# A gathered expert layer: the last two gathers split, the closing sum and norm in two halves of PSUM

**Trace summary.** How to read it: one execution, slowest core, us unless ns; L and a number is a source line. 1 busy time by engine, 2 the same in 40 slices (tenths; PEclk the granted TensorE clock), 3 DMA queues, 4 the chain that set the end, 5 groups by cost and what they waited for, 6 DMA issues and landing times.

```text
span 313.0 us, 2590 instructions; the slowest of 8 cores (311.1 to 313.0 us)
## 1 busy us (share of the span) xinstructions
PE 208.0 (66%) x867; PEld 85.6 (27%) x867; DVE 172.5 (55%) x445; ACT 50.6 (16%) x145; POOL 82.1 (26%) x84
## 2 busy tenths in 40 slices
PE   8699999999887367645606735632745766565761
PEld 8388448586754221101001101000100110101010
DVE  2483000740375298864698745598865555555544
ACT  1443000660120321100211100012100000000020
POOL 0101100400006302864212852220764232321000
PEclk9579999999999655985555995555895555555555
DMA  7999999980745999999999999999999999999941
GB/s 200 310 329 330 342 331 316 328 305 0 242 163 150 270 330 334 310 312 334 337 341 336 342 316 347 338 344 334 341 329 318 345 338 334 332 339 342 333 159 34
DMA packets 11845, 92.46 MB, mean 295 GB/s; under 512 B 1332, under 2 KB 1460, under 8 KB 2232
## 3 DMA queue, kind: packets, MB, share of 16 engines
q0 software_dynamic: 9216, 67.11, 64.1%
q1 hardware_dynamic: 2388, 24.82, 24.4%
q10 hardware_dynamic: 228, 0.36, 0.5%
HBM read 92.03 MB, written 0.26 MB: 295 GB/s over the span
## 4 chain that ended last, share of the span: by engine, by line
DMA 32%; PE 32%; DVE 17%; POOL 7%; issue 6%; another core or an unknown queue 3%; ACT 1%; POOLq 0%; DVEq 0%
DMA w_place<-in_experts,expert 32%; POOL w_place L1044 7%; PE psum L608 7%; PE psum L394 7%; PE psum L401 6%; PE psum L531 2%; PE psum L407 2%; PE psum L443 2%; DVE o_place L882 1%; PE psum L384 1%; PE psum L575 1%; DVE o_place L905 1%; DVE o_place L907 1%; DVE key_of L908 1%
## 5 line engine op out<-in xcount | busy, mean ns | idle before, releaser
L608 PE MATMUL psum<-w_place,diag 128*64 128x512 f32 x256 | 106.3, 934 | 84.5 <-DVE diag L954 84.5
L1044 POOL DMA_INDIRECT w_place<-in_experts,expert x64 | 74.6, 1165 | 147.9 <-PE psum L608 107.2
L944 DVE SCALAR_TENSOR_TENSOR o_place<-w_place,x 128x1024 f32<-128x1024 f32 x64 | 78.3, 1223 | 45.6 <-DMA w_place<-in_experts,expert 45.5
L608 PEld LDWEIGHTS psum<-w_place,diag 128*64 128x64 f32 x256 | 17.0, 184 | 173.7 <-DVE diag L954 173.7
L706 ACT ACTIVATE active<-hidden 128x1 f32<-128x1 f32 x64 | 13.0, 203 | 152.1 <-DVE o_place L944 152.1
L954 DVE TENSOR_SCALAR diag<-ident,active,gate 128x64 f32<-128x64 f32 x64 | 27.9, 436 | 17.4 <-ACT active L706 17.4
L394 PE MATMUL psum<-w_place,x_place 128*128 128x256 f32 (+1 forms) x80 | 21.0, 420 | 0.0
L401 PE MATMUL psum<-x_place,w_place 128*128 128x128 f32 (+1 forms) x80 | 19.7, 403 | 0.0
L394 PEld LDWEIGHTS psum<-w_place,x_place 128*128 128x128 f32 x80 | 15.9, 203 | 4.1 <-issue 0.2
L575 PE MATMUL psum<-q_place,o_place 128*64 128x256 f32 x128 | 14.3, 380 | 0.5 <-DVE o_place L872 0.5
L401 PEld LDWEIGHTS psum<-x_place,w_place 128*128 128x128 f32 x80 | 11.4, 191 | 7.3 <-issue 7.3
(11 more groups left out here) (143 smaller groups left out, 172.3 us busy)
## 6 DMA issues: line engine op xcount, KB each, us to landing
q_place<-in_wq SPq DMA_DIRECT2D x4, 2048.0 KB, 47.8
o_place<-in_w_out SPq DMA_DIRECT2D x1, 4096.0 KB, 45.4
w_place<-in_w_in SPq DMA_DIRECT2D x1, 3072.0 KB, 24.4
w_place<-in_w_in SPq DMA_DIRECT2D x2, 1536.0 KB, 31.6
q_place<-in_x_rolled SPq DMA_DIRECT2D x4, 512.0 KB, 9.0
w_place<-in_w_in SPq DMA_DIRECT2D x2, 1024.0 KB, 12.5
x_place<-in_keys SPq DMA_DIRECT2D x1, 1024.0 KB, 6.0
w_place<-in_experts,expert POOLq DMA_INDIRECT x64, 20.2
```

The source lines that it names most:

```text
L608: last = nc.tensor.matmul(y_ps[CHUNK * half:CHUNK * (half + 1), :], diag[:, s % DIAGS, :], ring[:, s % RING, D + half * 512:D + (half + 1) ...
L944: nc.vector.scalar_tensor_tensor(out=products[:, s % 2, :], in0=ring[:, s % RING, 0:D], scalar=1.0, in1=x1[:, :], op0=ALU.mult, op1=ALU.mu ...
L1044: nc.gpsimd.indirect_dma_start(out=ring[:, s % RING, :], out_offset=None, in_=experts, in_offset=bass.IndirectOffsetOnAxis(ap=expert[:, s: ...
```

**Old kernel.**

| | us |
|---|---|
| device time, median of 3 | 315.51 (315.33 to 317.44) |
| device time of the profiled execution | 314.83 |
| span of its slowest core (core 7), first to last instruction | 313.0 |
| spans of the eight cores | 311.1 to 313.0 |
| TensorE busy / VectorE busy / GpSimd busy | 208.0 / 172.5 / 82.1 |
| DMA over the span | 92.46 MB, mean 295 GB/s |
| DMA from 270 to 298 us | share 0.98 to 1.01 of the engines, 324 to 348 GB/s |

**Computes.**

```python
def layer_norm(x, g, b):
    xf = x.astype(jnp.float32)
    mu = jnp.mean(xf, axis=-1, keepdims=True)
    var = jnp.mean(jnp.square(xf - mu), axis=-1, keepdims=True)
    return ((xf - mu) * lax.rsqrt(var + LN_EPS) * g + b).astype(x.dtype)
...
    # peer_ffn: idx and g are 8 heads x 16 experts of each token
    def block(args):
        xb, idx, g = args
        hidden = jnp.einsum('pd,pkd->pk', xb, expert_u[idx])
        act = jax.nn.gelu(hidden.astype(jnp.float32), approximate=False).astype(xb.dtype)
        return jnp.einsum('pk,pkd->pd', g * act, expert_v[idx])
...
        ffn = peer_ffn(x, peer_wq[l], peer_keys[l], expert_u[l], expert_v[l])
        x = layer_norm(ALPHA * x + ffn, ln2_g[l], ln2_b[l])
```

**Modification.**

- The gathers of steps 62 and 63 become four of 512 KB: U of 62, U of 63, V of 62, V of 63. All four are issued after step 55's sum (before, the gather of step 62 followed the sum of step 54 and that of step 63 the sum of step 55). VectorE waits for the U part, TensorE for the V part.
- Alpha times x1 is put into PSUM by TensorE ahead of step 0, with a 64-column identity scaled by alpha.
- The sum of a step goes to two banks of 256 columns a half, in four matmuls in place of two. The statistics of the first bank are taken when its last matmuls are done, the others after the second bank.
- TensorE copies its own two pieces of the statistics and the other half's into PSUM, and VectorE joins them from there.
- The rows of the last norm are copied from PSUM to SBUF by ScalarE, ahead of the gelus.
- Three matmuls of 128 columns, whose result isn't used, stand ahead of each of the last six steps.

```diff
+WARM_STEPS, WARM_PER_STEP = 6, 3
+SPLIT_STEPS = 2
...
+        y_halves = psum[:, BANKS:BANKS + 2, 256:512]
+        pieces_ps = psum[:, BANKS + 1, 0:24]
...
+            for half in range(2):
+                own = slice(CHUNK * half, CHUNK * (half + 1))
+                for i in range(2):
+                    nc.tensor.matmul(y_halves[own, i, :], alpha_ident2[own, :], x1_split[own, i * 256:(i + 1) * 256],
+                                     start=True, stop=False)
+
+            def weighted_rows(s, i):
+                for half in range(2):
+                    at = D + half * 512 + i * 256
+                    last = nc.tensor.matmul(y_halves[CHUNK * half:CHUNK * (half + 1), i, :], diag[:, s % DIAGS, :],
+                                            ring[:, s % RING, at:at + 256], start=False, stop=(s == STEPS - 1))
+                return last
+
             for s in range(STEPS):
+                if s >= STEPS - WARM_STEPS:
+                    for _ in range(WARM_PER_STEP):
+                        nc.tensor.matmul(bank(("ln2", 1))[:, 0:P], ident, ident, start=True, stop=True)
                 pe.wait_ge(diag_done, s + 1)
-                for half in range(2):
-                    last = nc.tensor.matmul(y_ps[CHUNK * half:CHUNK * (half + 1), :], diag[:, s % DIAGS, :],
-                                            ring[:, s % RING, D + half * 512:D + (half + 1) * 512],
-                                            start=(s == 0), stop=(s == STEPS - 1))
-                last.then_inc(y_done, 1)
-            swap_stats(1, LN_2)
+                if s >= STEPS - SPLIT_STEPS:
+                    pe.wait_ge(gathered[s % RING], 16 * (s // RING + 1))
+                last = weighted_rows(s, 0)
+                if s == STEPS - 1:
+                    last.then_inc(y_half_done, 1)
+                weighted_rows(s, 1).then_inc(y_done, 1)
+
+            pe.wait_ge(stats_ready, 2)
+            own_pieces = stats[:, LN_2, :, :].rearrange("p a b -> p (a b)")
+            nc.tensor.matmul(pieces_ps[:, 0:12], ident, own_pieces, start=True, stop=True)
+            for half in range(2):
+                to, of = (slice(CHUNK * h, CHUNK * (h + 1)) for h in (half, 1 - half))
+                last = nc.tensor.matmul(pieces_ps[to, 12:24], ident[of, of], own_pieces[of, :], start=True, stop=True)
+            last.then_inc(stats_swapped, 1)
...
+            for i in range(2):
+                evac(("ln2", i), ln2_sb[:, i, :], bank(("ln2", i)))
...
-                dve.wait_ge(gathered[s % RING], 16 * (s // RING + 1))
+                if s >= STEPS - SPLIT_STEPS:
+                    dve.wait_ge(u_gathered[s - (STEPS - SPLIT_STEPS)], 16)
+                else:
+                    dve.wait_ge(gathered[s % RING], 16 * (s // RING + 1))
...
+            dve.wait_ge(y_half_done, 1)
+            nc.vector.bn_stats(stats[:, LN_2, 0, :], y_halves[:, 0, :])
             dve.wait_ge(y_done, STEPS)
-            link(nc.vector.scalar_tensor_tensor(out=x1_split, in0=x1_split, scalar=ALPHA, in1=y_ps,
-                                                op0=ALU.mult, op1=ALU.add))
-            split_variance(1, LN_2, x1_split)
...
+            nc.vector.bn_stats(stats[:, LN_2, 1, :], y_halves[:, 1, :]).then_inc(stats_ready, 1)
+            dve.wait_ge(stats_swapped, 2)
+            nc.vector.bn_aggr(mean_var[:, LN_2, :], pieces_ps).then_inc(var_ready, 1)
+            dve.wait_ge(var_ready, LN_2 + 1)
+            evacuated(dve, ("ln2", 1))
+            in_halves = x1_split.rearrange("p (i n) -> p i n", i=2)
+            link(nc.vector.scalar_tensor_tensor(out=in_halves, in0=y_halves, scalar=mean_var[:, LN_2, 0:1],
+                                                in1=ln2_sb[:, 0, :].rearrange("p (i n) -> p i n", i=2), op0=ALU.subtract, op1=ALU.mult))
+            split_shift(LN_2, ln2_sb[:, 1, :]).then_inc(out_ready, 1)
...
-            for s in range(STEPS):
+            for s in range(STEPS - SPLIT_STEPS):
                 if s % 8 == 0:
                     pool.wait_ge(expert_ready, s // 8 + 1)
                 if s >= RING:
                     pool.wait_ge(y_done, s - RING + 1)
...
+                gather(s, ring[:, s % RING, :], 0).then_inc(gathered[s % RING], 16)
+            pool.wait_ge(y_done, STEPS - RING)
+            for s in range(STEPS - SPLIT_STEPS, STEPS):
+                gather(s, ring[:, s % RING, 0:D], 0).then_inc(u_gathered[s - (STEPS - SPLIT_STEPS)], 16)
+            for s in range(STEPS - SPLIT_STEPS, STEPS):
+                gather(s, ring[:, s % RING, D:2 * D], D).then_inc(gathered[s % RING], 16)
```

More of the change, by code:

```diff
@@ L110, in psum_jobs @@
     jobs.extend([((what, hp), "dve" if what == "sc" else "act") for what, hp in ROUTING])
-    jobs.extend([(("ln2", i), "dve") for i in range(2)])
+    jobs.extend([(("ln2", i), "act") for i in range(2)])
     return jobs
@@ L143, in layer_program @@
         ident2 = sb("ident2", [P, CHUNK])[:, :]
+        alpha_ident2 = sb("alpha_ident2", [P, CHUNK])[:, :]
         w_place = sb("w_place", [P, RING * 2 * D])
@@ L178, in layer_program @@
         x1_split = in_o_place(D // 2)
+        ln2_sb = in_o_place(D).rearrange("p (i n) -> p i n", i=2)
         x1T = in_o_place(DC * CHUNK).rearrange("p (c t) -> p c t", c=DC)
@@ L293, in layer_program @@
         gathered = [sem(f"gathered{s}") for s in range(RING)]
+        u_gathered = [sem(f"u_gathered{i}") for i in range(SPLIT_STEPS)]
+        y_half_done = sem("y_half_done")
+        alpha2_set = sem("alpha2_set")
         dot_done = sem("dot_done")
@@ L603, in _ @@
                                        start=True, stop=True))
+            evacuated(pe, ("ln2", 1))
+            pe.wait_ge(alpha2_set, 1)
+            for half in range(2):
[9 more added lines that the diff above has]
+                return last
             for s in range(STEPS):
+                if s >= STEPS - WARM_STEPS:
+                    for _ in range(WARM_PER_STEP):
+                        nc.tensor.matmul(bank(("ln2", 1))[:, 0:P], ident, ident, start=True, stop=True)
                 pe.wait_ge(diag_done, s + 1)
-                for half in range(2):
-                    last = nc.tensor.matmul(y_ps[CHUNK * half:CHUNK * (half + 1), :], diag[:, s % DIAGS, :],
-                                            ring[:, s % RING, D + half * 512:D + (half + 1) * 512],
-                                            start=(s == 0), stop=(s == STEPS - 1))
-                last.then_inc(y_done, 1)
-            swap_stats(1, LN_2)
+                if s >= STEPS - SPLIT_STEPS:
[11 more added lines that the diff above has]
+            last.then_inc(stats_swapped, 1)
         @block.scalar
@@ L1001, in _ @@
                 .then_inc(ident2_set, 1)
+            pool.wait_ge(ident2_set, 1)
+            nc.gpsimd.tensor_scalar(alpha_ident2, ident2, ALPHA, None, ALU.mult).then_inc(alpha2_set, 1)
             pool.wait_ge(late_loaded, 16)
@@ L1036, in _, with gather @@
                 .then_inc(pooled, 1)
-            for s in range(STEPS):
+            def gather(s, out, first):
+                return nc.gpsimd.indirect_dma_start(
+                    out=out, out_offset=None, in_=experts, element_offset=first,
+                    in_offset=bass.IndirectOffsetOnAxis(ap=expert[:, s:s + 1], axis=0))
+            for s in range(STEPS - SPLIT_STEPS):
                 if s % 8 == 0:
```

**Outcome.** Run time went down by 0.51%.

| | before | changed |
|---|---|---|
| device time, us, median of 20 runs each | 316.18 (314.91 to 329.88) | 314.33 (312.74 to 320.87) |
| device time of the profiled execution | 314.83 | 315.92 |
| span of its slowest core | 313.0 | 314.1 |
| spans of its eight cores | 311.1 to 313.0 | 308.4 to 314.1 |

The ratio is 0.9949, with a 95% interval of 0.9933 to 0.9965: the changed kernel is faster, by half a per cent, some 1.6 us (the two medians of the table lie 1.85 us apart). The median before was 315.51 us when the prediction was made and is 316.18 us over 20 runs. Executions in which one die was disturbed are left out of every comparison; in one of the experiments this left only two.

What follows compares the result with a forecast made beforehand. The prediction took the gathers to bound the expert stage: a tail of 4.15 us in place of 8.0, less 0.3 for smaller packets, saves 3.5 us, taken as 3.2 for the slowest core, giving 312.3 us, between 311.0 and 314.3.

Steps and rivals of the forecast that it cites:

- a gain of 3.2 us: Whole kernel: likeliest gain, set under 3.5 us at full clock because the slowest of eight cores sets the time.
- the length of that way: Last landing to the end of the norm: 4.15 us at full clock in place of 8.0.
- the delay of the last landing: End of the gathers: no fewer bytes move, so the last landing stays within 0.3 us of its old place, 301.84 us.
- the 0.3 us that were taken off for smaller packets: Split last gathers: smaller packets take 0.3 us off the saving, leaving 3.5 us.
- the DMA engines full until the last landing: Expert stage: bound by the gathers, DMA engines full until the last lands, one MB about every 3 us.
- V 62 would land 1.5 us ahead of V 63 and the dummies cost 0.5 us: Last two steps: V parts land about 1.5 us apart; three dummies between their sums take 0.5 us at full clock.
- the norm would end 2.8 us after the sum: Last norm at full clock: ends 2.8 us after the sum, which ends about 1.35 us after the last landing.
- the clock would be full at the end on most cores: TensorE in the last steps: sums and dummies nearly fill it at half clock, so most cores end at full clock.
- The forecast's price for a core at half clock: Core still at half clock: step 62's sum and the dummies delay the last sum; only 1.3 us of gain left.

Runs made afterwards that it cites:

- the first experiments: Changed kernel with landing marks, without dummies ahead of step 63, with whole last gathers, without any dummies: ratios 0.9949, 0.9936, 0.9959, 0.9964 to the kernel before.

**Why the prediction missed: a shorter tail, but less shorter than forecast, and a later last landing.**

The forecast was 312.3 us, between 311.0 and 314.3, from a gain of 3.2 us. Measured were 314.33 us and a ratio of 0.9949 (0.9933 to 0.9965), a gain of 1.6 us, or 1.85 by the medians. The direction was right, and so was the outline of the mechanism, a shorter way from the last landing to the store. The steps that failed are the length of that way (4.15 us forecast, 5.0 measured at full clock) and the delay of the last landing (0.3 us forecast, 0.5 to 1.0 measured); beside them, in each of three profiles, the slowest core was not at full clock. The base also moved (316.18 us over 20 runs in place of 315.51 over three), which adds some 0.7 us to the time but has no part in the missing gain.

**The main cause of the measured gain.** The way from the last landing to the store became 3.0 us shorter, and a later last landing took 0.5 to 1.0 us of that back. From the last landing to the store, the kernel before needs 8.0 us on most cores, and the changed one 5.0 us on a core at full clock (seven of the eight cores of the run with marked landings). Some 0.9 us of the difference is the last sum at full clock (1.08 us in place of 1.98). Another 0.86 us is the add that is gone and the statistics taken half under the sum (from the end of the sum to the end of the second product 4.09 us before, 3.23 after). The remaining 1.2 us is the split: the dot, gelu and diagonal (1.9 us) no longer follow the last landing, but step 62's sum and the dummies still run 0.6 to 0.7 us past it.

Three small gains add up; none is the whole. Beside a kernel that differs from the changed one only in tiny marks of the landings, whose mean of the eight cores was 2.10 us (0.32 either way) under the kernel before, the mean was 0.50 us higher with the last gathers put back whole (tail 6.22 us, ratio 0.9959, from 0.9937 to 0.9982) and 0.39 us higher with no dummies at all (ratio 0.9964, from 0.9944 to 0.9984). Beside the changed kernel without marks, in another set of executions, these two are 0.9 and 0.8 us. So over half of the 2.10 us comes without the split, and over half without the dummies. That the add and the halves bring the rest is read from the trace (0.86 us), not from a run that takes them out.

**That the last landing would move by no more than 0.3 us.** This step failed by its size; no run shows the 0.3 us that were taken off for smaller packets. From step 61's dot to the last part's landing are 6.19 us with the split, by GpSimd marks that waited for each part, and 5.56 and 5.71 us in the kernel before. Two profiles without marks give 6.48 and 6.60, with V 62 taken from the start of its sum. So 0.5 to 1.0 us come back here. With whole gathers in the changed kernel it was 5.88, so the split itself may account for 0.3 us of it or more; single cores scatter by 0.3 to 0.5 us about these means of one profile each, which hardly resolves that. The last two parts take 1.3 us each, as fast as one whole last gather (2.5 us); the time is lost with the first two, 1.74 us from step 61 to U 62 and 1.88 from there to U 63, where the kernel before takes 3.05 us for step 62 as a whole. Why these are slow stays open. GpSimd held the gather of step 62 back until step 55's sum, but the last part was issued some 15 us ahead of its landing, so its queue had not run dry. The forecast also had the DMA engines full until the last landing. In the kernel before their share was 0.94, 0.53 and 0.08 in the last three microseconds (core 7, from 299 us on).

**That V 62 would land 1.5 us ahead of V 63 and the dummies cost 0.5 us.** They land 1.27 us apart, so step 62's sum ends 0.2 us before V 63 lands, and the three dummies are then nearly pure delay, 0.64 us when left out alone. This is the largest fault of the change that was found: without them the kernel stood at 0.9936 (0.9913 to 0.996) in place of 0.9949, two intervals that overlap, and its mean of the eight cores was 0.66 us lower than with marks and 0.26 us lower than without. The forecast had the last sum end 1.35 us after the last landing, where its own terms (two sums of 1.08 and the dummies' 0.5, less 1.5) give 1.16; it ended 1.8 us after it (5.03 less 3.26 from the sum's end to the store).

**That the norm would end 2.8 us after the sum.** It took 3.23 us. The forecast's own terms (half of the statistics 0.35, exchange and joining 0.92, the two products 1.73) give 3.0, not 2.8, a slip that cancels the one of the step above in its 4.15 us. The two halves of the statistics take 0.43 us each, not half of 0.70, and the second starts only when the first is done; 0.48 us of them are left behind the sum. The exchange, with six matmuls and the joining from PSUM, takes 1.02 us (308.17 to 309.19) against 0.92 before. This term and the one above make the tail 0.85 us longer than forecast.

**That the clock would be full at the end on most cores.** It was, on seven of eight cores in each of three profiles with the change's own dummies. With no dummies at all it was at 0.50 on every core from 296 to 300 us, so they do raise it. The Trainium skill (TensorE: Matmul & The Clock Gate, What's actually happening) says that the throttled clock is the default and that activity releases it; the traces agree. The forecast's price for a core at half clock, a gain of 1.3 us in place of 3.5, came close in the tail: 6.5 us from landing to store against 8.0, ahead of the later landing. What it did not see is which core that is. In all three profiles the core with the fallen clock was the slowest of the eight, with TensorE idle for 2.1 to 2.5 us ahead of V 62. At full clock the slowest core would have been 0.9 to 1.6 us earlier (an estimate from the same profiles: 1.5 to 1.6 us of longer tail, less where another core would then be the slowest). The idle time alone doesn't decide it: one core kept its clock over 2.67 us of idle, and with the dummies ahead of step 63 left out one lost it behind a wait of 1.81 us.

**How the sum closes.** The tail gives 2.95 us at full clock, less 0.19 for one core in eight that loses 1.5, less 0.5 to 1.0 for the landing, which is 1.8 to 2.3. The mean of the cores fell by 2.10 us on the chip of the first experiments, with marks, and by 1.77 us on another chip, without. The slowest core fell by 1.6 us on the first and by 1.8 us on the other; the difference between mean and slowest moves by half a microsecond from one set of runs of one kernel to the next.

**Whether a split gather completes piece by piece.** It does. The Trainium skill (DMA: Bandwidth & Descriptors, Why a DMA increments its semaphore by 16 and not by 1) says that a transfer runs on up to 16 engines which finish independently, and that only the full count means that all has landed. The trace agrees: on core 0 of the changed kernel the engines' share falls from 0.89 to 0.65, 0.26 and 0.10 in the three microseconds up to 300, and it fell likewise in the kernel before, so this is not the split's. A theory made from this, that V 62 and V 63 are complete almost together, was wrong: they land 1.27 us apart, though in the last microsecond ahead of V 63's mark the share was only 0.03 to 0.08 on every core, about one engine of 16. That it is one engine that works off both parts is the likely reading and was not shown.

**What to carry to other kernels.**

Work that only keeps a clock up belongs into waits that stay waits: placed between two steps whose data land 1.27 us apart, with 1.08 us of work for each, three small matmuls cost 0.64 us of a 5 us tail. When a last transfer is split so that its first part can be worked on early, count what of the step before it now stands behind the last landing, and measure the landing itself, as 1.2 us less of tail came out as 0.3 to 0.5 us less of time beside the kernel with marks. On eight cores look at the slowest one by itself: in three profiles of three it was the one whose clock had fallen, which the mean of the eight hides; what that costs over many executions was not separated here.

**What had not been expected of the hardware.**

- The last two parts of 512 KB land at a steady distance, 1.26 to 1.29 us apart on all eight cores, though the DMA share is only 0.03 to 0.08 in the last microsecond; one step earlier in the kernel before, 1 MB took 3.05 us.
- The clock fell from 1.00 to 0.50 behind waits of TensorE of 2.50, 2.07 and 2.23 us and stayed over one of 2.67 us, with the same TensorE instructions. With the last three dummies left out it fell on one core behind a wait of 1.81 us.
- The sum as four matmuls of 256 columns takes as long as two of 512: 1.08 us at full clock and 1.98 at half, in both forms.
